# FoX attention in a hybrid decoder block: value products in alternating halves of the output bank

**Profiler page.** The page is one execution under the profiler, slowest core; times in us unless marked ns, Lnnn a source line. Parts: engine busy times, 40 slices in busy tenths (PEclk is TensorE's granted clock), DMA queues, the critical chain, the costliest instruction groups (busy, mean ns, idle before and its releaser), DMA issues.

```text
span 2632.2 us, 44282 instructions
## 1 busy us (share of the span) xinstructions
PE 2442.9 (93%) x15950; PEld 1892.9 (72%) x15951; DVE 1691.5 (64%) x2215; ACT 1267.2 (48%) x1545; POOL 290.4 (11%) x181
## 2 busy tenths in 40 slices
PE   5999999799996979589999999999999999999997
PEld 4877787566665768467777777777777777777775
DVE  5341400164578344668877787789979997778776
ACT  4232311143457023346555565566656665556555
POOL 1000000000000100001111112111102111121211
PEclk9899999797999999789999999999999999999999
DMA  6122311400002423169698797699969997888768
GB/s 202 49 73 87 101 53 44 170 18 18 18 25 82 131 84 118 66 210 371 232 318 285 253 332 265 230 367 370 346 222 380 349 334 232 278 300 315 265 230 283
DMA packets 236564, 533.31 MB, mean 203 GB/s; under 512 B 15115, under 2 KB 33835, under 8 KB 236363
## 3 DMA queue, kind: packets, MB, share of 16 engines
q1 hardware_dynamic: 195328, 455.80, 47.8%
q0 software_dynamic: 18352, 57.95, 8.7%
q10 hardware_dynamic: 22811, 18.58, 2.2%
HBM read 486.71 MB, written 45.57 MB: 202 GB/s over the span
## 4 chain that ended last, share of the span: by engine, by line
PE 34%; DVE 11%; issue 7%; ACT 2%; DMA 2%; DVEq 1%; ACTq 0%; SPq 0%; POOL 0%; POOLq 0%
PE psum L258 8%; PE psum L259 8%; PE psum L260 8%; PE psum L2018 5%; DVE wlo L1881 4%; DVE mlo L1881 2%; PE psum L1972 2%; DMA raw<-w_up_dram 2%; ACT mhi L1777 1%; PE psum L1995 1%; PE psum L2002 1%; DVE up_part L1896 1%; DVE gate_part L1887 1%; DVE gate_part L1892 1%; DVEq L1636 1%
## 5 line engine op out<-in xcount | busy, mean ns | idle before, releaser
L1881 DVE TENSOR_TENSOR wlo<-raw,whi 128x2048 fp32r<-128x2048 f32 x256 | 585.3, 2286 | 118.9 <-ACT whi L1777 116.4
L1777 ACT ACTIVATE whi<-raw 128x2048 fp32r<-128x2048 f32 x256 | 487.4, 1911 | 194.2 <-DMA raw<-w_up_dram 153.7
L1881 DVE TENSOR_TENSOR mlo<-mraw,mhi 128x2048 fp32r<-128x2048 f32 x128 | 292.8, 2287 | 64.5 <-ACT mhi L1777 64.5
L258 PE MATMUL psum<-whi,xT_hi 128*128 128x512 f32 x768 | 311.3, 405 | 0.0
L259 PE MATMUL psum<-wlo,xT_hi 128*128 128x512 f32 x768 | 305.4, 398 | 0.0
L260 PE MATMUL psum<-whi,xT_lo 128*128 128x512 f32 x768 | 305.3, 398 | 0.0
L1777 ACT ACTIVATE mhi<-mraw 128x2048 fp32r<-128x2048 f32 x128 | 241.5, 1913 | 22.0 <-DMA mraw<-w_down_dram 20.9
L258 PE MATMUL psum<-whi,hT_hi 128*128 128x512 f32 (+3 forms) x600 | 236.5, 394 | 1.2 <-PE psum L260 1.2
L259 PE MATMUL psum<-wlo,hT_hi 128*128 128x512 f32 (+3 forms) x600 | 232.4, 387 | 0.0
L260 PE MATMUL psum<-whi,hT_lo 128*128 128x512 f32 (+3 forms) x600 | 231.6, 386 | 0.0
L258 PEld LDWEIGHTS psum<-whi,xT_hi 128*128 128x128 f32 x768 | 145.6, 190 | 39.0 <-issue 8.3
(11 more groups left out here) (281 smaller groups left out, 4737.4 us busy)
## 6 DMA issues: line engine op xcount, KB each, us to landing
raw<-w_up_dram SPq DMA_DIRECT2D x196, 1024.0 KB, 7.4
mraw<-w_up_dram SPq DMA_DIRECT2D x66, 1024.0 KB, 8.4
raw<-w_down_dram SPq DMA_DIRECT2D x64, 1024.0 KB, 7.6
mraw<-w_down_dram SPq DMA_DIRECT2D x64, 1024.0 KB, 7.0
raw<-w_in_dram SPq DMA_DIRECT2D x16, 1024.0 KB, 6.4
gate_d<-stage ACTq DMA_DIRECT2D x32, 256.0 KB
side<-gate_d POOLq DMA_DIRECT2D x32, 256.0 KB, 3.0
xin<-x_dram POOLq DMA_DIRECT2D x8, 512.0 KB, 4.4
```

Of the source, the lines that this page charges most:

```text
L258: pe.matmul(dst, x_hi, w_hi, start=first, stop=False)
L1777: act.activation(mhi[m % MRING][:, :, :], mraw[m % MRING][:, :, :], ACT.Copy).then_inc(m_hi, 1)
L1881: dve.tensor_tensor(mlo[m % MRING][:, :, :], mraw[m % MRING][:, :, :], mhi[m % MRING][:, :, :].bitcast(f32), ALU.subtract).then_inc(m_lo, 1)
```

**Starting point.**

| | before |
|---|---|
| time, median of 3 (lowest to highest) | 2629.77 us (2625.08 to 2630.15) |
| profiled execution, its own time | 2633.97 us |
| profiled execution, span | 2632.2 us |
| granted TensorE clock, mean over the span | 0.963 of full |
| TensorE matmul busy | 2442.9 us (93%) |
| VectorE busy | 1691.5 us (64%) |
| ScalarE busy | 1267.2 us (48%) |
| FoX attention, first scores to last value product | 509.4 to 774.8 us |

**Computes.**

```python
FOX_HEADS, HEAD_DIM, BLOCK, N_META = 8, 64, 128, 16
def _fox_attention(q, k, v, log_f):
    ...
    def one_block(args):
        qi, Fi, i = args
        s = jnp.einsum('bqhd,bkhd->bhqk', qi, k, preferred_element_type=jnp.float32) * scale
        s = s + Fi[..., :, None] - FT[:, :, None, :]
        qpos = i * BLOCK + jnp.arange(BLOCK)
        mask = (pos[None, :] <= qpos[:, None]) & key_ok[None, :]
        s = jnp.where(mask[None, None], s, NEG_INF)
        p = jax.nn.softmax(s, axis=-1)
        return jnp.einsum('bhqk,bkhd->bqhd', p.astype(v.dtype), v)
```

**Change tried.** Key blocks with an even number accumulate in partitions 0 to 63 of bank 7, those with an odd number in partitions 64 to 127, each half with its own first and last product. When the fourth unit of a group is done, ScalarE copies the half that the head doesn't own into the head's rows of `token_major` (`other_half`), and VectorE then adds the half that the head owns (`store`), where it copied before. The semaphore `s_pv` is counted up by the last two products of a job instead of by the last one. The wait for the values `V`, which stood ahead of the first scores, now stands ahead of the first value product.

```diff
@@ -713,6 +713,9 @@
             for g in range(0, len(blocks), 4):
                 jobs_of[u].append(len(att_jobs))
                 att_jobs.append((u, blocks[g:g + 4]))
+        pv_count = [0]
+        for _, blocks in att_jobs:
+            pv_count.append(pv_count[-1] + min(2, len(blocks)))
 
         PT_RING = 6
         s_kq = [sem("s_kq0"), sem("s_kq1")]
@@ -727,6 +730,7 @@
         s_norm = sem("s_norm")
         s_pv = sem("s_pv")
         s_den = sem("s_den")
+        s_half = sem("s_half")
         s_O = sem("s_O")
 
         PAIRS = SH // 2
@@ -789,6 +793,8 @@
 
             def wide_ring(w, a):
                 return (N_JOBS + 2 * w + a) % PT_RING
+
+            EVEN, ODD = slice(0, HD), slice(HD, 2 * HD)
 
             def job_done(eng, j):
 
@@ -853,6 +859,21 @@
                         act.activation(token_major[:, FW // P + p, t * P:(t + 2) * P], wide_out[w % 2],
                                        ACT.Copy).then_inc(w_O, 1)
 
+                    def other_half(u):
+                        h, i = att[u]
+                        tiles = groups[0] if i in groups[0] else groups[1]
+                        rows, other = (EVEN, ODD) if h % 2 == 0 else (ODD, EVEN)
+                        act.wait_ge(s_pv, pv_count[jobs_of[u][-1] + 1])
+                        at = 0
+                        while at < GROUP:
+                            n = 1
+                            while at + n < GROUP and tiles[at + n] == tiles[at] + n:
+                                n += 1
+                            ins = act.activation(token_major[rows, h // 2, tiles[at] * P:(tiles[at] + n) * P],
+                                                 bank(7)[other, at * P:(at + n) * P], ACT.Copy)
+                            at += n
+                        ins.then_inc(s_half, 1)
+
                     exponential(0)
                     for u in range(N_UNITS):
                         if u % 8 == 2 and u // 8 < RING:
@@ -865,10 +886,12 @@
                             n = len(att_jobs[j][1])
                             act.wait_ge(s_pt, j + 1)
                             if j >= PT_RING:
-                                act.wait_ge(s_pv, j - PT_RING + 1)
+                                act.wait_ge(s_pv, pv_count[j - PT_RING + 1])
                             act.activation(probsT[j % PT_RING][:, 0:n, :],
                                            bank(5 + j % 2).rearrange("p (b q) -> p b q", b=4)[:, 0:n, :],
                                            ACT.Copy).then_inc(s_pt_act, 1)
+                        if u % GROUP == 0 and u:
+                            other_half(u - 1)
                     for w in range(len(wide)):
                         if w + 1 < len(wide):
                             wide_exponential(w + 1)
@@ -878,9 +901,11 @@
                             if old >= 0:
                                 act.wait_ge(w_pv, old + 1)
                             else:
-                                act.wait_ge(s_pv, N_JOBS + old + 1)
+                                act.wait_ge(s_pv, pv_count[N_JOBS + old + 1])
                             act.activation(probsT[wide_ring(w, a)][:, :, :],
                                            bank(5 + a).rearrange("p (b q) -> p b q", b=4), ACT.Copy).then_inc(w_pt_act, 1)
+                        if w == 0:
+                            other_half(N_UNITS - 1)
                         if w >= 2:
                             wide_store(w - 2)
                     for w in range(len(wide) - 2, len(wide)):
@@ -962,14 +987,14 @@
                         h, i = att[u]
                         tiles = groups[0] if i in groups[0] else groups[1]
                         rows = slice(HD * (h % 2), HD * (h % 2) + HD)
-                        dve.wait_ge(s_pv, jobs_of[u][-1] + 1)
+                        dve.wait_ge(s_half, u // GROUP + 1)
                         at = 0
                         while at < GROUP:
                             n = 1
                             while at + n < GROUP and tiles[at + n] == tiles[at] + n:
                                 n += 1
-                            ins = dve.tensor_copy(token_major[rows, h // 2, tiles[at] * P:(tiles[at] + n) * P],
-                                                  bank(7)[rows, at * P:(at + n) * P])
+                            dst = token_major[rows, h // 2, tiles[at] * P:(tiles[at] + n) * P]
+                            ins = dve.tensor_tensor(dst, dst, bank(7)[rows, at * P:(at + n) * P], ALU.add)
                             at += n
                         ins.then_inc(s_O, 1)
 
@@ -1032,14 +1057,17 @@
                         h, i = att[u]
                         if u % GROUP == 0 and u and j == jobs_of[u][0]:
                             pe.wait_ge(s_O, u // GROUP)
+                        if j == 0:
+                            pe.wait_ge(s_kv, 16 * 2)
                         job_done(pe, j)
-                        rows = slice(HD * (h % 2), HD * (h % 2) + HD)
+                        n_keys = len(key_blocks(h, i))
                         at = (groups[0] if i in groups[0] else groups[1]).index(i)
                         for m, (b, (c, n, tile)) in enumerate(blocks):
-                            ins = pe.matmul(bank(7)[rows, at * P:(at + 1) * P], V[0:n, tile, h * HD:(h + 1) * HD],
-                                            probsT[j % PT_RING][0:n, m, :], start=(b == 0),
-                                            stop=(b == len(key_blocks(h, i)) - 1))
-                        ins.then_inc(s_pv, 1)
+                            ins = pe.matmul(bank(7)[ODD if b % 2 else EVEN, at * P:(at + 1) * P],
+                                            V[0:n, tile, h * HD:(h + 1) * HD], probsT[j % PT_RING][0:n, m, :],
+                                            start=(b < 2), stop=(b >= n_keys - 2))
+                            if m >= len(blocks) - 2:
+                                ins.then_inc(s_pv, 1)
 
                     def wide_score(w):
                         p, t = wide[w]
@@ -1088,7 +1116,6 @@
                                 if k == 3:
                                     ins.then_inc(w_pv, 1)
 
-                    pe.wait_ge(s_kv, 16 * 2)
                     scores(0)
                     scores(1)
                     for u in range(N_UNITS):
```

**Effect.** New time over old: 1.0103, so slower.

| | before | after |
|---|---|---|
| time, median (lowest to highest) | 2629.96 us (2625.08 to 2648.38, 4 runs) | 2656.68 us (2647.18 to 2683.22, 4 runs) |
| profiled execution, span | 2632.2 us | 2656.5 us |
| granted TensorE clock, mean over the span | 0.963 | 0.940 |
| TensorE matmul busy | 2442.9 us | 2470.9 us |
| first scores of FoX | 509.39 us | 501.80 us |

The change makes the kernel slower: the ratio is 1.0103, with a 95% interval of 1.0065 to 1.0141. FoX starts 7.6 us earlier and ends 19.3 us later. At the end of the window stage 21.4 of the 24.3 us between the two profiled spans are there; the last 2.9 us were not traced further.

What follows compares the result with a forecast made beforehand. The prediction took TensorE to bound the kernel where the change acts, in FoX. Its terms, 46 + 12 - 11 - 5 = 42 us gained, led from 2629.96 us before to a forecast of 2588 us, between 2571 and 2605.

Steps and rivals of the forecast that it cites:

- the factor for the clock: FoX value products on TensorE: 43 us gained at full clock, raised to about 46 us for stretches below full clock.
- the 3% for slower: Whole kernel: a chance of 0.03 that the change makes it slower, against 0.94 for faster by over 0.2%.
- The product pace: FoX value products: alternating halves overlap as in the window stage, 129 to 68 ns each, 704 x 61 ns, 43 us gained.
- The values: First scores of FoX: they stand still 16.13 us for the values; with 4 us for keys and queries, about 12 us gained.
- The handover: Output bank, sixteen times: ScalarE copies, then VectorE adds, free about 0.9 us later; 0.7 us each counted, 11 us lost.
- The further 5 us: FoX: with value products half as long, TensorE meets the softmax chain more often, some 5 us lost.
- The rival: FoX halves don't overlap, each product's weight load holds the pace: 12 us back, handovers cost 21, 2639 us; slower given 0.03.

**Why the prediction was wrong.**

**The main cause.** The change cost about 27 us (2656.68 against 2629.96 us) because TensorE ran at 1.2 GHz through most of the first half of the FoX attention. From 560 to 600 us the granted clock is 0.54 in place of 0.90, from 640 to 696 us 0.59 in place of 0.91. What holds it down is the work that the change made: value products of neighbouring key blocks that go to alternating halves and overlap. With all instructions, waits and copies of the change kept, and only the products sent to one half of the output bank, the kernel took 2626.32 us and the clock was back at 0.80 to 1.00. The clock falls in both kernels for another reason: in the first four heads ScalarE and VectorE split a block of weights for a later stage (1.91 and 2.29 us), and where this leaves TensorE idle, for 1.5 to 2.6 us, the clock mostly falls. With the splits moved out of the stage the clock of the changed kernel was 1.00 from 556 to 736 us. Before the change it was back 8 to 20 us after such a gap; after it, about 37 us, behind a gap of 1.53 us and behind gaps of 2.55 us alike. Nor is the earlier start to blame: with the wait for the values moved and nothing else, the clock was full from about 520 us, where the changed kernel reached it at 562 us.

**The sum that ought to have been made.** Each head has one burst of 18 product instructions, that of its nine-block unit. Four heads, from the first such burst to the fifth, took 177.8 us after and 139.8 us before, a loss of 38.0. The later four heads ran at full clock at 2.8 us less each, a gain of 11.2, and the stage began 7.6 us earlier. 38.0 - 11.2 - 7.6 = 19.2 us, and the last value product of FoX starts 19.3 us later. At the full-clock pace the four heads would take 112.3 us before and 101.0 after. So the low clock, with the gaps at the splits, cost 27.5 us before and 76.7 us after, 49 us more, against 30 us that the change would have won at full clock.

**The step that failed** was the factor for the clock: "about 46 us with the stretches that run below the full clock". It took the low stretches of the profile before as given, and stretched the gain by them. They were not given: whether and when the clock comes back hangs on the work that TensorE does at half clock, and the change altered that work. The rows for asking were there. The page before had slices at 7 among slices at 9, at the very place of the change, and the timeline showed the clock falling behind idle gaps and coming back later. The range and the 3% for slower left no room for it.

**The product pace was over-stated.** I took 61 ns off each of 704 instructions, from the window stage, where 16 take 1.09 us. In FoX 16 take 1.45 us and 18 take 1.45 us, 4 take 0.79 us as before, all at full clock. The durations of all unit sizes fit this: two neighbouring 128-key blocks share one slot of 0.22 us, but the last block, with its 16 meta keys, shares none. The Trainium skill, "TensorEngine Tiling (Array Packing)", section "Key Properties", says that a change of tiling mode, not just of tile, drains the engine; the trace agrees with it as far as the 16-row product never overlaps. That such a product is a change of mode, no run here shows; none took the meta block away. Against the kernel with one half, a full-clock head shrank by 28.51 - 25.26 = 3.25 us, 26 us over eight heads, where I had counted 43.

**The values.** I predicted 12 us for the wait ahead of the first scores; 7.6 came. Without it TensorE waits 8.02 us for the queries' load, where I had estimated 4 us. With this part alone the kernel took 2619.53 us against 2630.33, with an interval that reaches no change.

**The handover** of the output bank was put at 0.7 us for each of 16 groups, 11 us. It cost 0.45 us a head, 3.6 us in all (28.51 against 28.06 us); the trace shows 0.38 us of idle time before the nine-block burst of a full-clock head. The further 5 us for meeting the softmax chain more often show at full clock as 0.29 us a head ahead of the transposes, 2.3 us, and behind two of the four splits as a gap of 2.55 us in place of 1.54.

**The rival** that I named, halves that don't overlap and a kernel at 2639 us, was the wrong one. They overlap, and the harm came with that. Had the clock been full all through, the terms as measured would give 8 x 2.81 + 7.6 = 30 us of gain in place of 42.

**What to carry to other kernels.**

Before you shorten TensorE's work in a stage, read the granted clock there in small windows. Where it falls and comes back, find what TensorE did just before each rise and ask whether the change thins that out; a mean of 0.9 in a stretch is no constant to multiply by. Where a side job on other engines opens a gap of two microseconds, keep TensorE's long single-half products behind it, and put the overlapping ones where no such gap is. With alternating halves in the last four heads alone, behind the last split, the kernel took 2610.86 us against 2632.17, a ratio of 0.9928 (0.9902 to 0.9954).

**What the runs showed of the hardware.**

- A TensorE that the profile shows busy does not by that get its clock back. From 568 to 604 us after the change the matmuls have no gap (36.00 of 36 us busy), and the clock reads 0.50 in every window of 4 us up to 600. The Trainium skill, "TensorE: Matmul & The Clock Gate", section "What's actually happening", says "the default state is throttled, and activity releases the throttle". The trace agrees in the direction of it: the clock fell behind idle gaps and rose in dense work. The runs add what TensorE did at half clock before each rise. With the products in one half the clock fell 12 times behind a split in four kernels. Eight times it was full again by the end of the 16-instruction burst that follows (3.1 to 3.9 us), four times only by the end of the 14-instruction burst after it (2.6 to 3.0 us). With alternating halves the same two bursts take 2.58 and 2.16 us, and the clock stayed at 0.50 through both, behind all seven falls in the changed kernel and in the one with the wait put back; it rose 34 to 38 us after the fall. No run separates the overlap from the shorter bursts that come of it, so why the clock stays down is not shown.
- At full clock the two kinds of product hold the clock equally well: with the splits moved out of the stage it reads 1.00 from 558 to 736 us with alternating halves, and from 536 to 752 us with one half.
- An idle gap as short as 1.54 us was followed by half clock at 591.86 us, and one of the same length at 562.08 us was not. What decides between them is not shown.
- Moving the four weight splits to the window stage moved the low clock with them: in the kernel before it reads 0.84 from 756 to 836 us with them, in place of 1.00, and that stage takes 79 us from first to last value product in place of 61.
